# Sigmoid of the attentions' gates as 1/(1+exp(-x)) in six pieces during the softmax stage

### What is the reference?

```python
o_a = sweep(q_full, k_full, v_a, softmax_causal)        # 8 heads
y_a = (o_a * silu(gate_a)) @ w_branch_mla
o_b = sweep(q_sb, k_sb, v_sb, stick_breaking)           # 8 heads, sigmoids and cumulative products
y_b = (o_b * silu(gate_b)) @ w_branch_sb
y_m = (cross_attention(q_m, mem) * silu(gate_m)) @ w_branch_mem
g_a, g_b, g_m = split(sigmoid(x @ w_merge_gate + b_merge_gate))
out = (g_a*y_a + g_b*y_b + g_m*y_m) @ w_out
return layer_norm(ALPHA * x + out)
```

### Which lines change?

The two ScalarE sigmoids and the two VectorE products are gone. In their place, six pieces of two gate blocks (128x512 elements) each: in slot s ScalarE takes exp(-x), in slot s+1 GpSimd adds 1 and bounds the sum, in slot s+2 VectorE takes the reciprocal, and GpSimd then multiplies it into the gates. The slots s are 10, 14, 18, 22, and two more that begin at slot 26 and slot 30 at the earliest, behind the projections that they read. The waits for the gates now count six pieces. The load estimate of slots 43 to 48 is lowered by 0.7 us each, one quarter's worth, so `schedule` hands these slots more quarters.

```diff
-    sig_first = c.at(214, "sig_first", [P, 8, NQ])
-    sig_last = c.at(133, "sig_last", [P, 4, NQ])
+    gate_exp = c.at(214, "gate_exp", [P, 2, NQ])
...
-    load = [busy(g) for g in range(SLOTS)]
+    load = [busy(g) - (0.7 if BLOCKS * H + 3 <= g < BLOCKS * H + 9 else 0.0) for g in range(SLOTS)]
...
-    last_gates = max(OFF + 2, slot_of[15])
+    gate_slot = [10, 14, 18, 22, max(26, slot_of[13] + 1), max(30, slot_of[15] + 1)]
...
             if g == THIRD_SLOT:
-                act.wait_ge(gates_done, 1)
+                act.wait_ge(gates_done, sig.GATES)
+                act.wait_ge(freed, BLOCKS * H)
                 fill.high(act, THIRD)
...
-            if g == OFF + 1:
-                act.wait_ge(inverted, H)
-                act.activation(sig_first[:], gates[:, 0:8], ACT.Sigmoid).then_inc(sig_done, 1)
-            if g == last_gates:
-                act.wait_ge(fill.read, 16)
-                act.activation(sig_last[:], gates[:, 8:NGATE], ACT.Sigmoid).then_inc(sig_done, 1)
+            for i in range(sig.GATES):
+                if g == gate_slot[i]:
+                    act.wait_ge(fill.read, 2 * i + 2 if i < 4 else 2 * i + 6)
+                    if i:
+                        act.wait_ge(gates_done, i)
+                    act.activation(gate_exp[:], gates[:, 2 * i:2 * i + 2], ACT.Exp, scale=-1.0).then_inc(exp_of_gate, 1)
...
-            if g == OFF + 2:
-                dve.wait_ge(sig_done, 1)
-                dve.tensor_tensor(gates[:, 0:8], gates[:, 0:8], sig_first[:], ALU.mult).then_inc(gates_done, 1)
-            if g == last_gates + 1:
-                dve.wait_ge(sig_done, 2)
-                dve.tensor_tensor(gates[:, 8:NGATE], gates[:, 8:NGATE], sig_last[:], ALU.mult).then_inc(gates_done, 1)
+            for i in range(sig.GATES):
+                if g == gate_slot[i] + 2:
+                    dve.wait_ge(one_more, i + 1)
+                    dve.reciprocal(gate_exp[:], gate_exp[:]).then_inc(over_one, 1)
...
+            for i in range(sig.GATES):
+                if g == gate_slot[i] + 1:
+                    pool.wait_ge(exp_of_gate, i + 1)
+                    pool.tensor_scalar(gate_exp[:], gate_exp[:], 1.0, LARGE, ALU.add, ALU.min).then_inc(one_more, 1)
+                    pool.wait_ge(over_one, i + 1)
+                    two = gates[:, 2 * i:2 * i + 2]
+                    pool.tensor_tensor(two, two, gate_exp[:], ALU.mult).then_inc(gates_done, 1)
```

More of the change, by code:

```diff
@@ L829 @@
 MEM_SPLIT = OFF + BLOCKS * H + 1
+LARGE = 3e38
 THIRD, THIRD_SLOT = OWN + 2, OFF + 4
@@ L876, in __init__ @@
         self.m_high, self.m_low = c.sem("mem_high"), c.sem("mem_low")
+        self.GATES = NGATE // 2
 def attend(c, sig, tok, qry, splits, ident, keys, c_tok, queries, wv, mask, mask_loaded, own_key_in, kb, vb, og, gates, spare,
@@ L923, in attend @@
     other_done = c.sem("other_done")
-    sig_done, gates_done, first_gated = c.sem("sig_done"), sig.gates_done, c.sem("first_gated")
+    exp_of_gate, one_more, over_one = c.sem("exp_of_gate"), c.sem("gate_one_more"), c.sem("gate_over_one")
+    gates_done, first_gated = sig.gates_done, c.sem("first_gated")
     gated, parts_added = sig.gated, c.sem("parts_added")
@@ L1457, in output @@
             pool.wait_ge(summed, h + 1)
-            pool.wait_ge(gates_done, 1)
+            pool.wait_ge(gates_done, 4)
             by = gates[rows, blk]
@@ L1599, in sync @@
             elif u == 3:
-                sp.wait_ge(sig.gates_done, 2)
+                sp.wait_ge(sig.gates_done, sig.GATES)
             elif u == 4:
@@ L1830, in gate_output @@
                               ).then_inc(mo_low, 1)
+        dve.wait_ge(sig.gates_done, sig.GATES)
         for u in range(w.RING):
```

### Where does the old version spend its time?

One profiled execution on the slowest core, in us unless ns is written; L12 is line 12 of the kernel. 1 busy time (PEld: TensorE's weight loads), 2 busy tenths in 40 slices (PEclk: granted clock), 3 DMA queues, 4 the chain that ended last, 5 costly groups with the idle time before them and its releaser, 6 DMA issues. The chain is left out here.

```text
span 665.1 us, 10547 instructions; the slowest of 8 cores (656.3 to 665.1 us)
## 1 busy us (share of the span) xinstructions
PE 623.6 (94%) x4164; PEld 579.4 (87%) x4164; DVE 408.6 (61%) x691; ACT 325.4 (49%) x585; POOL 136.8 (21%) x98
## 2 busy tenths in 40 slices
PE   7999999999999999899999998889899899988993
PEld 6899899899899898799999998878888799988982
DVE  3643043044054577766666559889988987568764
ACT  4542032033043676655544568457667667454341
POOL 0000000000000000001010014597787863011300
PEclk9999999999999999999999999789999999989997
DMA  8696085883462533821111065387767526763321
GB/s 226 228 249 168 27 191 146 261 190 96 127 159 64 176 96 96 207 64 33 33 33 33 1 190 158 96 255 221 222 162 225 184 66 209 234 221 111 125 82 64
DMA packets 40384, 95.19 MB, mean 143 GB/s; under 512 B 2896, under 2 KB 19664, under 8 KB 37776
## 3 DMA queue, kind: packets, MB, share of 16 engines
q1 hardware_dynamic: 40336, 94.53, 48.8%
HBM read 76.69 MB, written 17.83 MB: 142 GB/s over the span
## 5 line engine op out<-in xcount | busy, mean ns | idle before, releaser
L725 POOL TENSOR_TENSOR ring_w_lo<-ring_w_raw,ring_w_hi 128x1024 fp32r<-128x1024 f32 x12 | 30.6, 2547 | 394.3 <-ACT ring_w_hi L719 394.3
L752 PE MATMUL job<-xo_hi,ring_w_hi 128*128 128x256 f32 x288 | 85.4, 297 | 0.0
L753 PE MATMUL job<-xo_lo,ring_w_hi 128*128 128x256 f32 x288 | 82.3, 286 | 0.0
L754 PE MATMUL job<-xo_hi,ring_w_lo 128*128 128x256 f32 x288 | 82.3, 286 | 0.0
L1451 POOL TENSOR_TENSOR w<-w,sb_keep 128x512 f32<-128x512 f32 x40 | 53.4, 1340 | 37.5 <-DVE sb_keep L1372 26.3
L1178 ACT ACTIVATE block_T<-turn 128x512 fp32r<-128x512 f32 x48 | 28.8, 600 | 63.2 <-PE turn L1098 62.5
L1098 PE MATMUL turn<-ident,w 128*128 128x128 f32 x320 | 49.9, 279 | 9.5 <-POOL w L1451 5.3
L752 PEld LDWEIGHTS job<-xo_hi,ring_w_hi 128*128 128x128 f32 x288 | 56.3, 195 | 1.5
L725 DVE TENSOR_TENSOR ring_w_lo<-ring_w_raw,ring_w_hi 128x1024 fp32r<-128x1024 f32 x38 | 48.7, 1287 | 13.8 <-ACT ring_w_hi L719 13.6
L753 PEld LDWEIGHTS job<-xo_lo,ring_w_hi 128*128 128x128 f32 x288 | 56.2, 195 | 0.8
L754 PEld LDWEIGHTS job<-xo_hi,ring_w_lo 128*128 128x128 f32 x288 | 55.9, 194 | 0.0
(11 more groups left out here) (368 smaller groups left out, 1880.6 us busy)
## 6 DMA issues: line engine op xcount, KB each, us to landing
ring_w_raw<-in_w_gate SPq DMA_DIRECT2D x24, 512.0 KB, 4.8
ring_w_raw<-in_w_last SPq DMA_DIRECT2D x21, 512.0 KB, 4.3
ring_w_raw<-in_w_own SPq DMA_DIRECT2D x20, 512.0 KB, 3.6
vb<-v_stage SPq DMA_DIRECT2D x16, 512.0 KB, 4.1
sb_v<-vb SPq DMA_DIRECT2D x8, 1024.0 KB, 10.3
sb_k<-kb SPq DMA_DIRECT2D x14, 512.0 KB, 7.4
x_raw<-in_xT SPq DMA_DIRECT2D x12, 512.0 KB, 5.5
kb<-kv_w_raw SPq DMA_DIRECT2D x8, 512.0 KB, 6.2
```

The source lines that it names most:

```text
L725: dve.tensor_tensor(lo, self.raw[u % self.RAW], as_f32(hi), ALU.subtract).then_inc(self.low_done[u % 2], 1)
L752: pe.matmul(bank, wh, xh, start=(k == 0), stop=False)
L753: pe.matmul(bank, wh, xl, start=False, stop=False)
L754: mm = pe.matmul(bank, wl, xh, start=False, stop=(k == KT - 1))
```

### How long did it take before?

| what | us |
|---|---|
| median of three runs | 669.28 (668.37 to 724.53) |
| profiled execution | 666.9 |
| its span, slowest core (core 4) | 665.1 (cores 656.3 to 665.1) |
| busy in the span: PE / DVE / ACT / POOL | 623.6 / 408.6 / 325.4 / 136.8 |

### What happened to the run time?

Run time stayed within half a per cent, down by 0.41%.

Over 18 runs each, the kernel takes 665.77 us after the change against 668.94 us before; the ratio is 0.9959, with a 95% interval of 0.9945 to 0.9973. That is 2.7 us less (0.0041 of 668.94), a small gain that is clear of noise. The medians are over all 18 runs and lie 3.2 us apart; the ratio leaves out four runs before and two after the change that took over 684 us.

A forecast was written before the change was run, and what follows sets the result against it. It took TensorE to bound the softmax stage and the chain over VectorE to bound from the overlap on. Sum: 669.3 - 3.8 - 0.5 + 1.2 = 666.2 us; it predicted 666.0 us, range 661.0 to 672.0 us.

The forecast's parts named there:

- the moved matmuls: Quarters moved from the full softmax stage to where TensorE idles: could bring 1 to 2 us, counted as 0.5 us.
- the added pieces: Six pieces in the softmax stage: most of each 3.4 us delay absorbed, 0.2 us TensorE loss each, 1.2 us in all.
- the products taken out of the overlap: Two VectorE products leave the overlap: 3.8 us counted as time on the path, ScalarE's 3.0 us as hidden beside it.
- The bound for one reciprocal, 3.38 us: Softmax stage: the slowest VectorE row of 128x512 bounds each reciprocal at 3.38 us; six take 20 us.
- VectorE's 13.4 us of free time in 40 us: Softmax stage: VectorE has 13.4 of 40 us to spare, some 33 us free over the pieces' about 100 us.
- about 1.3 was assumed: Softmax stage: each of a piece's two GpSimd operations takes about 1.3 us, by the page's row of the same shape.
- The way to the slower side: Softmax stage: each reciprocal stalls TensorE about 1.8 us; six cost 10.8 us against 4.3 us gained, ending at about 675.8 us.

### Why the prediction's time was right and its sum was not

The prediction gave 666.0 us, 0.5% below before, and the kernel took 665.8 us. The direction and the size hold. That the time came out so near is luck: of the three terms in its sum, the moved matmuls were worth 2.2 us more than counted, the added pieces cost 1.9 us more, and the products taken out of the overlap were worth 1.1 us less, and these errors cancel. Stage times below are means of eight cores: the softmax stage runs from the first softmax score matmul to the first stick-breaking sigmoid, the stick-breaking stage, which holds the overlap, from there to GpSimd's last weight product.

- **Main cause.** The gain is that of the schedule, which moves matmuls out of the softmax stage. With the lowered load estimate alone and the sigmoids left in the overlap, the softmax and stick-breaking stages together take 277.3 us; before they took 280.0 us, and with the whole change 277.6 us. The times of the slowest of cores 0 to 3 agree: 3.7 us less with the schedule alone (668.7 to 665.0), and 3.7 us less with the whole change, in another batch of runs (669.2 to 665.5). On the new schedule the rewritten sigmoid nets about nothing: it takes 2.7 us out of the overlap (145.7 to 143.0 us in the stick-breaking stage), and its reciprocals put 3.1 us into the softmax stage (131.5 us with a short operation in their place, 134.6 us with them). Together: -2.7 - 2.7 + 3.1 = -2.3 us by the stages; the kernel's time fell by 2.7 us.
- **"They could bring 1 to 2 us more ... so I count 0.5 us" for the moved quarters: the failed step.** The prediction had not counted the quarters (a quarter of a projection, six matmuls). Slots 43 to 46 got four more of them, taken from the stage in which TensorE was busy for 40.0 of 40 us, and a quarter's six matmuls start 0.12 us apart in the trace, so it takes 0.7 us. The softmax stage fell by 3.8 us (135.4 to 131.6): about 2.8 us of matmuls, 0.9 us from a wait at its head that shrank from 2.3 to 1.4 us, and 0.4 us in the mean from clock drops behind that wait that two of eight cores had shown (rough parts: they add up to 4.1). The stick-breaking stage grew by only 1.1 us; TensorE had been busy for 34.4 of 40 us there. The added quarters and their weight splits together cost no more than that.
- **"I count 0.2 us ... for each piece, 1.2 us in all": the other failed step.** The bound for one reciprocal, 3.38 us, was near the 3.34 us measured, but by luck: it was that of a scan which took 3.38 us beside a GpSimd instruction of 3.35 us, and 1.27 us elsewhere. What was wrong is how much of a reciprocal the slots' slack absorbs. With a 0.7 us operation in place of the reciprocal the softmax stage fell from 134.6 to 131.5 us, so each reciprocal costs 0.5 us, not 0.2; with the schedule of before it cost 0.9 us (141.6 against 136.3 us for six). VectorE's 13.4 us of free time in 40 us was real, but its timeline shows it in gaps of 0.3 to 1.7 us, and an instruction of 3.3 us is longer than any of these. In 80 us of the changed kernel TensorE waited five times for VectorE, 1.6 us in all, and never with the short operation. GpSimd's adding step took 1.92 us where about 1.3 was assumed; on the new schedule this cost nothing.
- **VectorE's 3.8 us in the overlap, all counted as time on the path, with ScalarE's 3.0 us hidden: the size was too high, the mechanism is not shown.** Without the sigmoids and products, on the old schedule, the stick-breaking stage fell by 3.2 us; on the new schedule, by 2.7 us. So the work did lie on the path in large part, and not all of VectorE's 3.8 us did. Both engines' work was always taken out together, so no run tells whose it was; VectorE was the busier of the two there (35.6 of 40 us against 23.8).
- **The way to the slower side was real, at half its size.** The prediction gave 675.8 us if each reciprocal stalled TensorE by 1.8 us. With the six pieces on the old schedule the kernel was in fact slower than before, 672.6 against 668.7 us on cores 0 to 3: the softmax stage took 141.6 us instead of 135.4. There a GpSimd weight split came right behind one reciprocal and held a small VectorE instruction for 2.3 us, TensorE waited 2.6 us, and on six of eight cores its granted clock then fell below full. With a short operation in place of the reciprocal the split held the same instruction as long, and TensorE did not wait there; in the changed kernel, where a reciprocal stands ahead of the same release without such a split, the wait is 0.5 us. So the two halves of the change do not add: the pieces alone lose, the schedule alone gains as much as both.

What stays open: of the 3.1 us that the reciprocals cost, the waits and idle gaps of TensorE explain 1.7 us; the other 1.4 us is in matmuls that the trace counts as busy. The granted clock between 396 and 446 us (410 and 460 on cores that started later), in about 50 us from the overlap on, was 0.93 in the mean of eight cores before (0.90 to 0.97), 0.96 with the schedule alone and 0.97 in the changed kernel; how much of the stick-breaking stage's differences the clock carries is not separated. Nor was it tried whether shorter reciprocals, of one block each, would fit the gaps.

### What carries over to other kernels?

When a change touches the numbers that a schedule is made from, work out the new distribution and count what moved out of the stage with the full engine: each unit of matmul work taken from a TensorE-bound stage into a stage where TensorE idles is worth its whole length, less what it adds there. Free time of an engine that works in order is not one block: before placing a long instruction there, compare its length with the longest single gap, not with the sum. And when a change has two parts, run each alone, since a total can agree with a wrong sum.

### What did the hardware show?

- A reciprocal of 128x512 fp32 on VectorE took 3.33 to 3.35 us in every profiled execution, against 0.68 us for a maximum of the same tile: 4.9 times as long. The Trainium skill, page "VectorE: DVE Perf Modes", section "First, the fixed hardware budget", says that the reciprocal runs as an iterative divide with a repeat count of 8. The trace agrees that it is far slower than the maximum; if the whole time grew with that count, it would take an estimated 5.4 us (8 times 0.68), and the measurement decides for 3.34.
- GpSimd's add and bound with two constants took 1.92 us for 128x512, longer than its product of two tensors of that shape, 1.29 us, though it reads only one.
- A small VectorE instruction can take as long as the GpSimd instruction beside it: 2.27 us for 128x2 elements while GpSimd worked on a 2.34 us weight split, against 0.17 us otherwise. A scan of 128x512 in the overlap took 3.42 us beside a GpSimd split of 3.88 us, and 1.27 us at other places.
- A wait of TensorE of 2.3 to 2.6 us was followed by a lower granted clock on some cores and not on others, in the same kernel. Where it came, the stage was about 1.5 us longer (136.5 against 135.0 us); behind the wait of at most 1.4 us in the two executions of the changed kernel the stage took 134.5 to 134.7 us on all cores.
